# An eight-core hybrid block whose repeated rows, doubled tables and half a mask no longer come by DMA, with one sum moved ahead on GpSimd and a front of six pieces

## The edit

- `rows` carries only the 64 weights of the index keys' norm (128 x 64 instead of 128 x 704). The weights of the `q`, `kv` and HGRN norms come as seven columns of `cols`, one weight per partition, and are applied behind the transposes: on ScalarE's copies `cqT`, `ckvT` and `olatT`, and in the copy `oaT`, which moves from ScalarE to VectorE and takes the factor 0.5. The second `silu` product (line 1356) goes. VectorE's norms of `cq` and `lat` become `tensor_scalar` and no longer wait for `rows`.
- The rotary tables hold each cosine and sine once (half the bytes of `rope_k` and `rope_q`); `rotate` reads the cosine twice and takes the minus sign as an operand.
- `mask` comes for 64 partitions; ScalarE copies it to the other 64.
- `const` is the identity alone; GpSimd makes `fold` from it late.
- `final_rows` comes as two rows, and a new step `fin` on TensorE spreads them over 64 partitions each in a bank, from which VectorE multiplies.
- On GpSimd `xq` is made after half 3 instead of after half 4, and `rsqrt` stands ahead of half 5.
- The front comes in six pieces instead of eight, starting with four chunks of weights and two of `x`.

```diff
-             [("down", 0), ("uT", GROUPS - 1)] + [("down", g) for g in range(1, GROUPS)] + [("yss",)])
+             [("down", 0), ("fin",), ("uT", GROUPS - 1)] + [("down", g) for g in range(1, GROUPS)] + [("yss",)])
-FRONT = (("w", 0, 2), ("x", 0, 1), ("x", 1, 2), ("w", 2, 4), ("x", 2, 4), ("w", 4, 8), ("x", 4, 6), ("x", 6, 8))
+FRONT = (("w", 0, 4), ("x", 0, 2), ("x", 2, 4), ("w", 4, 8), ("x", 4, 6), ("x", 6, 8))
...
-                    sp.dma_start(cst[:], const).then_inc(ident_in, 16)
+                    sp.dma_start(ident, const).then_inc(ident_in, 16)
-                    sp.dma_start(causal[:], mask).then_inc(masks_in, 16)
+                    sp.dma_start(causal[0:Q, :], mask).then_inc(masks_in, 16)
-                    sp.dma_start(final_row[:], final_rows).then_inc(final_in, 16)
+                    sp.dma_start(final_row[0:Q + 1:Q, :], final_rows).then_inc(final_in, 16)
...
             link(pool.memset(minus_half, -0.5))
-            split(2)
+            split(1)
             pool.wait_ge(x_lo_made, KT)
             pool.tensor_tensor(xq[:], x_hi[:, :, 0:Q].bitcast(f32), x_lo[:, :, 0:Q].bitcast(f32), ALU.add).then_inc(xq_made, 1)
             split(1)
             taken(pool, ("ms",))
             rsqrt(x_rs, x_ms).then_inc(x_rstd, 1)
-            split(2)
+            split(3)
...
+            pool.wait_ge(ident_in, 16)
+            for n in range(2):
+                pool.tensor_tensor(fold[:, n * Q:(n + 1) * Q], ident[:, 0:Q], ident[:, Q:P], ALU.add).then_inc(fold_made, 1)
             pool.wait_ge(y_mean, 1)
...
+                elif name == "fin":
+                    pe.wait_ge(one_set, 1)
+                    pe.wait_ge(final_in, 16)
+                    free(step)
+                    for side in range(2):
+                        at = slice(side * Q, side * Q + 1)
+                        last = pe.matmul(bank_of(step)[side * Q:(side + 1) * Q, :], one[at, 0:1].to_broadcast([1, Q]),
+                                         final_row[at, :], start=True, stop=True)
+                    filled(last, step)
...
-            copy(cqT[:], ("cqT",), bank_of(("cqT",))[:, 0:2 * Q].rearrange("p (n t) -> p n t", n=2))
+            full(act, ("cqT",))
+            for n in range(QL // P):
+                last = act.activation(cqT[:, n, :], bank_of(("cqT",))[:, n * Q:(n + 1) * Q], ACT.Copy,
+                                      scale=col[:, V_Q + n:V_Q + n + 1])
+            take(last, ("cqT",))
-            copy(ckvT[:], ("ckvT",))
+            copy(ckvT[:], ("ckvT",), scale=col[:, V_KV:V_KV + 1])
...
+            act.wait_ge(masks_in, 32)
+            act.activation(causal[Q:P, :], causal[0:Q, :], ACT.Copy).then_inc(causal_made, 1)
             for t in range(TT):
                 copy(kdT[:, t, :], ("kdT", t))
...
-            copy(oaT[:], ("oaT",), bank_of(("oaT",))[:, 0:HP * P])
-            copy(olatT[:], ("pv",))
+            copy(olatT[:], ("pv",), scale=col[:, V_KV:V_KV + 1])
...
-            dve.wait_ge(rows_in, 32)
             dve.wait_ge(s_rstd, 1)
-            dve.scalar_tensor_tensor(cq[:], cq[:], s_rs[0:Q, 0:1], row[0:Q, R_Q:R_Q + QL], ALU.mult,
-                                     ALU.mult).then_inc(cq_normed, 1)
+            dve.tensor_scalar(cq[:], cq[:], s_rs[0:Q, 0:1], None, ALU.mult).then_inc(cq_normed, 1)
...
-                link(dve.tensor_tensor(t1, src, cos, ALU.mult))
-                link(dve.tensor_tensor(t2[:, :, 0:hw], src[:, :, hw:2 * hw], sin[:, :, 0:hw], ALU.mult))
-                link(dve.tensor_tensor(t2[:, :, hw:2 * hw], src[:, :, 0:hw], sin[:, :, hw:2 * hw], ALU.mult))
+                twice = lambda t: t.rearrange("p t (s c) -> p t s c", s=2)
+                link(dve.tensor_tensor(twice(t1), twice(src), cos.unsqueeze(2).to_broadcast([P, src.shape[1], 2, hw]), ALU.mult))
+                link(dve.scalar_tensor_tensor(t2[:, :, 0:hw], src[:, :, hw:2 * hw], -1.0, sin, ALU.mult, ALU.mult))
+                link(dve.tensor_tensor(t2[:, :, hw:2 * hw], src[:, :, 0:hw], sin, ALU.mult))
...
             link(dve.scalar_tensor_tensor(silu[:], tg[:], 1.0, hg[:], ALU.add, ALU.mult))
-            link(dve.scalar_tensor_tensor(silu[:], silu[:], 0.5, row[:, R_HG:R_HG + HP * P], ALU.mult, ALU.mult))
...
+            weight = col[:, V_HG:V_HG + H].unsqueeze(2).to_broadcast([P, H, Q])
+            full(dve, ("oaT",))
+            take(dve.scalar_tensor_tensor(oaT[:].rearrange("p (h t) -> p h t", t=Q),
+                                          bank_of(("oaT",))[:, 0:HP * P].rearrange("p (h t) -> p h t", t=Q), 0.5, weight,
+                                          ALU.mult, ALU.mult), ("oaT",))
...
-            dve.wait_ge(final_in, 16)
-            link(dve.tensor_tensor(res[:], h1[:], final_row[:], ALU.mult))
+            full(dve, ("fin",))
+            link(dve.tensor_tensor(res[:], h1[:], bank_of(("fin",))[:], ALU.mult))
```

More of the change, by code:

```diff
@@ L126, in filled_in @@
         return PE_ORDER.index(key + (PARTS - 1,))
+    if name == "fin":
+        return len(PE_ORDER)
     return n
@@ L223, in hybrid_block @@
     causal = place("causal", [P, T])
-    RK_AT = region(TT * 2 * QK * 4)
-    rk = place("rk", [P, TT, 2 * QK], RK_AT)
+    RK_AT = region(JH * P * 4)
+    rk = place("rk", [P, TT, QK], RK_AT)
     qaT = place("qaT", [P, JH, P], RK_AT)
-    rq = place("rq", [P, 2 * QK])
-    row = place("row", [P, N_ROWS])
+    rq = place("rq", [P, QK])
+    row = place("row", [P, IDX])
     col = place("col", [P, N_COLS])
@@ L291, in hybrid_block @@
     olatT = place("olatT", [P, JH * P], RELU_AT)
-    final_row = place("final_row", [P, N], RELU_AT + 2048)
+    final_row = place("final_row", [Q + 1, N], RELU_AT + 2048)
     WORK_AT, BIAS_AT = region(2048), region(2048)
@@ L1261, in _ @@
             dve.tensor_scalar(s_ms, s_ms, EPS, None, ALU.add).then_inc(s_mean, 1)
-            dve.wait_ge(rows_in, 32)
-            dve.wait_ge(s_rstd, 1)
-            dve.scalar_tensor_tensor(cq[:], cq[:], s_rs[0:Q, 0:1], row[0:Q, R_Q:R_Q + QL], ALU.mult,
-                                     ALU.mult).then_inc(cq_normed, 1)
-            for t in range(TT):
-                last = dve.scalar_tensor_tensor(lat[:, t, 0:LAT], lat[:, t, 0:LAT], s_rs[:, 1 + t:2 + t],
-                                                row[:, R_KV:R_KV + LAT], ALU.mult, ALU.mult)
-            last.then_inc(lat_normed, 1)
+            dve.wait_ge(s_rstd, 1)
+            dve.tensor_scalar(cq[:], cq[:], s_rs[0:Q, 0:1], None, ALU.mult).then_inc(cq_normed, 1)
+            for t in range(TT):
+                last = dve.tensor_scalar(lat[:, t, 0:LAT], lat[:, t, 0:LAT], s_rs[:, 1 + t:2 + t], None, ALU.mult)
+            last.then_inc(lat_normed, 1)
+            dve.wait_ge(rows_in, 32)
             for t in range(TT):
@@ L1485, in shape_constants @@
     s, t = np.arange(P)[:, None], np.arange(P)[None, :]
-    const = np.concatenate([s == t, s % Q == t % Q], axis=1).astype(np.float32)
+    const = (s == t).astype(np.float32)
     s, t = s[:Q], t[:, :Q]
@@ L1492, in shape_constants @@
     seen = (place[None, :] >= 0) & (place[None, :] <= own[:, None])
-    mask = np.where(np.concatenate([seen, seen]), 0.0, NEG).astype(np.float32)
+    mask = np.where(seen, 0.0, NEG).astype(np.float32)
     def table(pos):
@@ L1500, in table @@
             cos, sin = np.cos(ang), np.sin(ang)
-            out += [cos, cos, -sin, sin]
+            out += [cos, sin]
         return np.concatenate(out, axis=1).astype(np.float32)
-    rope_k = table(np.maximum(place, 0)).reshape(TT, P, 2 * QK).transpose(1, 0, 2).reshape(P, TT * 2 * QK)
+    rope_k = table(np.maximum(place, 0)).reshape(TT, P, QK).transpose(1, 0, 2).reshape(P, TT * QK)
     return const, levmask, mask, rope_k, table(np.concatenate([own, own]))
@@ L1583, in lay_out @@
                            a["mlp_norm_w"].reshape(2, KT // 2, P).transpose(1, 0, 2).reshape(KT, P),
[L1584 to L1590 removed]
+                           a["hgrn_lower_bounds"].reshape(2 * H, P), a["dsa_q_norm_w"].reshape(QL // P, P),
+                           a["dsa_kv_norm_w"].reshape(1, P),
+                           a["hgrn_out_norm_w"].reshape(HP, HP, P).transpose(1, 0, 2).reshape(H, P)]).T
+    rows = np.repeat(a["dsa_kidx_norm_w"], P, axis=0)
     shared = {"mem": a["mem"][0].T.reshape(KT, P, M).transpose(1, 0, 2).reshape(P, KT * M), "stream": weight_units(a), "uk": uk,
               "wuv": a["dsa_w_uv"][0].transpose(1, 0, 2).reshape(LAT, DH * VD), "cols": cols, "rows": rows,
[L1593 removed]
+              "final_rows": a["final_norm_w"].reshape(2, N)}
     tokens = a["x"][0]
```

31 lines of the change are left out of this document (13 added, 18 removed).

## The computation

```python
xn = rmsnorm(h, attn_norm_w); proj = xn @ w_in
hq, hf, hv, hg, cq, ckv, kr, kidx, widx, mq, gate_logits = jnp.split(proj, split_at, axis=-1)
o_a = hgrn2_mix(hq, hf, hv, lb)
o_a = rmsnorm(o_a, hgrn_out_norm_w) * silu(hg)
o_b = dsa_mix(rmsnorm(cq, dsa_q_norm_w), rmsnorm(ckv, dsa_kv_norm_w), kr, rmsnorm(kidx, dsa_kidx_norm_w), widx, ...)
o_c = mem_cross(mq, mem, mem_norm_w, w_mem_kv)
gates = sigmoid(gate_logits)
merged = gates[0] * (o_a @ w_br_hgrn) + gates[1] * (o_b @ w_br_dsa) + gates[2] * (o_c @ w_br_mem)
h = h + merged @ w_out
h = h + jnp.square(jax.nn.relu(rmsnorm(h, mlp_norm_w) @ w_mlp_up)) @ w_mlp_down
return rmsnorm(h, final_norm_w)
```

## The kernel as it stood

| what | us |
|---|---|
| three runs | 297.84, 272.96, 273.12; median 273.12 |
| the profiled execution, whole | 275.88 |
| its span, first to last instruction, slowest core (0) | 273.8 |
| spans of the other cores | 267.5 to 272.4 |
| busy on the slowest core: TensorE / VectorE / ScalarE / GpSimd | 237.1 / 113.5 / 87.1 / 61.6 |
| bytes by DMA, mean rate | 80.66 MB, 295 GB/s |

### One profiled run, no edit

The page is one execution under the profiler, slowest core; times in us unless marked ns, Lnnn a source line. Parts: engine busy times, 40 slices in busy tenths (PEclk is TensorE's granted clock), DMA queues, the critical chain, the costliest instruction groups (busy, mean ns, idle before and its releaser), DMA issues.

```text
span 273.8 us, 3343 instructions; the slowest of 8 cores (267.5 to 273.8 us)
## 1 busy us (share of the span) xinstructions
PE 237.1 (87%) x1317; PEld 137.5 (50%) x1317; DVE 113.5 (41%) x217; ACT 87.1 (32%) x163; POOL 61.6 (23%) x48
## 2 busy tenths in 40 slices
PE   0599549999999999999799999899999999965571
PEld 0378416767455646765789664655533333311120
DVE  1378300228699999998961014813100000000003
ACT  3387140652853830618044304621101011000001
POOL 0003083930681490030365720000000000000000
PEclk9999968999999999999999999999999999999998
DMA  5999999998999989479099999999999999999950
GB/s 111 273 353 298 339 330 323 327 314 300 287 294 336 294 273 306 186 266 336 17 294 300 324 333 328 354 333 332 341 350 340 332 352 330 317 308 356 328 230 38
DMA packets 13343, 80.66 MB, mean 295 GB/s; under 512 B 1616, under 2 KB 1936, under 8 KB 4624
## 3 DMA queue, kind: packets, MB, share of 16 engines
q1 hardware_dynamic: 13328, 80.45, 89.6%
HBM read 80.18 MB, written 0.26 MB: 294 GB/s over the span
## 4 chain that ended last, share of the span: by engine, by line
issue 42%; DVE 23%; PE 19%; DMA 8%; SPq 4%; POOL 2%; ACT 1%; POOLq 0%
DMA slot<-in_stream 8%; PE bank L649 5%; DVE work L1350 4%; DVE stat L1349 4%; PE bank L630 4%; PE bank L632 4%; PE bank L631 4%; DVE b L1329 2%; SPq L492 2%; DVE mn_lo L1376 2%; DVE lev L1363 2%; POOL w_lo L544 2%; DVE A L1383 1%; DVE bo L1328 1%; PE bank L679 1%
## 5 line engine op out<-in xcount | busy, mean ns | idle before, releaser
L544 POOL TENSOR_TENSOR w_lo<-slot,w_hi 128x1024 fp32r<-128x1024 f32 (+1 forms) x17 | 41.0, 2419 | 71.0 <-ACT w_hi L1006 71.0
L649 PE MATMUL bank<-slot,xq 128*64 128x512 f32 (+1 forms) x160 | 35.9, 591 | 6.9 <-POOL xq L562 6.9
L649 PE MATMUL bank<-slot,uT 128*64 128x512 f32 x128 | 30.1, 601 | 10.3 <-DMA slot<-in_stream 10.3
L548 POOL TENSOR_TENSOR stat<-stat 128x2 f32<-128x2 f32 (+3 forms) x5 | 5.6, 1112 | 118.6 <-DVE stat L1478 110.9
L649 PE MATMUL bank<-slot,hT 128*64 128x512 f32 x128 | 28.5, 595 | 0.0
L1006 ACT ACTIVATE w_hi<-slot 128x1024 fp32r<-128x1024 f32 (+1 forms) x18 | 18.4, 1043 | 27.6 <-PE bank L632 15.3
L1472 DVE SCALAR_TENSOR_TENSOR h<-bank,stat,h 128x512 f32<-128x512 f32 x1 | 0.8, 750 | 63.4 <-PE bank L649 63.4
L649 PEld LDWEIGHTS bank<-slot,uT 128*64 128x64 f32 x128 | 8.3, 136 | 30.7 <-DMA slot<-in_stream 15.5
L649 PEld LDWEIGHTS bank<-slot,xq 128*64 128x64 f32 x160 | 11.1, 144 | 24.6 <-issue 16.1
L630 PE MATMUL bank<-w_hi,x_hi 128*128 128x512 f32 (+2 forms) x64 | 22.9, 359 | 0.0
L630 PE MATMUL bank<-x_hi,w_hi 128*128 128x512 f32 x32 | 14.2, 442 | 9.8 <-DVE x_lo L1223 9.7
(11 more groups left out here) (260 smaller groups left out, 383.5 us busy)
## 6 DMA issues: line engine op xcount, KB each, us to landing
slot<-in_stream SPq DMA_DIRECT2D x67, 1024.0 KB, 17.6
xr<-in_x SPq DMA_DIRECT2D x3, 512.0 KB, 10.2
slot<-in_stream SPq DMA_DIRECT2D x2, 640.0 KB, 24.9
memr<-in_mem SPq DMA_DIRECT2D x1, 1024.0 KB, 27.1
slot<-in_stream SPq DMA_DIRECT2D x2, 488.0 KB, 11.9
slot<-in_stream SPq DMA_DIRECT2D x1, 976.0 KB, 21.3
slot<-in_stream SPq DMA_DIRECT2D x2, 256.0 KB, 6.7
xr<-in_x SPq DMA_DIRECT2D x2, 256.0 KB, 7.8
```

Of the source, the lines that this page charges most:

```text
L544: pool.tensor_tensor(lo, whole, hi.bitcast(f32), ALU.subtract).then_inc(split_done, 1)
L548: return pool.tensor_tensor(rs, ms, minus_half[:, 0:rs.shape[-1]], ALU.pow)
L649: last = pe.matmul(bank_of(key)[side * Q:(side + 1) * Q, at:at + width], lhs(n * ks + kk), w[:, ws:ws + width], start=kx == 0, stop=kx == ...
```

## A guess before measuring

VectorE's chain to the last mn_lo, set back by TensorE's wait for xq, was taken to bound the stream's restart, with the weight stream pacing after it. 7.7 + 0.2 + 0.78 = 8.7 us gave 264.4 us from 273.12, range 260.8 to 268.8.

## On the chip

Faster: a run takes 2.8% less time than it did.

The changed kernel takes 266.26 us in the median of six runs (265.05 to 266.82); the kernel before, beside it on the same chip, 273.76. The ratio is 0.972, interval 0.9685 to 0.9755: 7.5 us less. Predicted was 264.4, within 260.8 to 268.8: the sign and the range held, the sum was 1.9 us too good. Later sets of runs gave 266.68 for the changed kernel against 274.55, ratio 0.9712. In some executions the cores of one die were granted a lower clock and took some per cent longer (297.84 us is one), and all medians and ratios here leave these out. The kernel before takes 272.96 to 274.88 us from one set of runs to the next, so kernels of different sets are compared by their ratios.

A forecast was written before the change was run, and what follows sets the result against it.

The forecast's parts named there:

- `xq` as the joint: TensorE's 6.86 us wait for GpSimd's xq before the gates; making xq earlier was to start sm(1,0) 7.7 us earlier.
- Path (b): TensorE's own work from first matmul (11.7) through 21.3 us, gates 3.65 and ms 0.6, putting sm(1,0)'s start at 37.2.
- the bounds by packets and by bytes: Landing of the front's second piece: 8.1 us if time goes by packets, 12.1 if by bytes; 10.1 was taken.
- Path (a): sm(1,0)'s start by its split half: sm(1) landing at 33.3, less 0.2, plus 3.3 us for the split, 36.4.
- VectorE's own edits at 0: Norm weights moved to ScalarE's copies and rotary edits, all where VectorE waits for hf(1,1): 0 us.
- `silu`: Dropping the second product at line 1356 on VectorE's chain: between 0 and 0.46 us, 0.2 taken.
- Rival 4: More than the sum: the first scan misses GpSimd's half 8, 2.0 us more, 12.8 us in all, 260.3; chance 0.06.
- Early bytes 0: The 0.77 MB dropped ahead of the restart save nothing, since the stream is not the bound there.
- `final_rows` 0.78: Behind the restart, cutting final_rows from 0.262 MB to two 2 KB rows shortens the weight stream by 0.78 us.
- 1: TensorE's clock falls at other pauses, costing 3.4 us: 267.8, or 269.8 with the front by bytes; chance 0.10.
- 2: Only bytes count: TensorE's block does not move and 1.02 MB save 3.1 us, 270.0; chance 0.10.
- 3: The front's slow ramp goes by bytes and lasts, sm(1) lands at 46.0, 3.4 us slower, 276.5; chance 0.04.

The follow-up runs named there:

- order_only: The kernel before with only GpSimd's order changed: xq after half 3, rsqrt ahead of half 5; 266.01 us, ratio 0.9749.
- front_undone: The changed kernel with the old front of eight pieces; 265.84 us, ratio 0.9728 to the kernel before.
- norm_undone: The changed kernel with the weights of the q and kv norm back on VectorE, read from repeated rows; 266.43 us, ratio 0.9689.
- bytes_back: The changed kernel with 0.508 MB of transfers into a spare tile put back ahead of proj; 266.49 us, ratio 0.9689 to the kernel before.
- order_undone: The changed kernel with GpSimd's old order, xq behind half 4; 271.27 us, ratio 0.994 to the kernel before.
- fin_undone: The changed kernel with the final row loaded again as 128 repeated rows and no fin step; ratio 0.9728, executions of 267.13 and 267.92 us.
- half13_late: The changed kernel with GpSimd's split of half 13 held until the last mn_lo, and fold made on VectorE; 264.74 us, ratio 0.9635.
- vector_halves: The changed kernel with VectorE making w_lo of halves 8, 9, 12, 13 and fold, ScalarE copying S behind lev's exponent; 260.5 us, ratio 0.9478.

## Looking back

### Why the prediction held, point by point

- **`xq` as the joint: right.** order_only gives 7.0 of the 7.5 us. `sm(1,0)` starts 7.4 us earlier in the mean (42.76 to 35.39, both executions of each), 7.7 were forecast. Path (b) binds as said: on seven of the eight cores the gates follow `sm(0,1)`, and `sm(1,0)` the sums, without a pause.
- **The terms of (b), mis-sized against each other.** The sums with their overhead took 0.84 us at full clock too (4.50 less 3.65), not 0.6. From the first matmul to the gates it was 20.4 us (32.67 less 12.27; 20.4 in the mean too), not 21.3: that stretch holds pauses that shrink when the start is late. The forecast's first matmul at 11.7 was 12.27 on the slowest core and 10.5 in the mean; the piece landed between the bounds by packets and by bytes. But front_undone shows that this term hardly counts: 1.8 us at the first matmul are 0.2 at the gates. The sum moved the block by whatever the first matmul moved, and that step was wrong. The start came 0.6 too late and the sums took 0.25 more, the stretch between them 0.9 less: that 37.2 was met at 37.17 is luck, and 7.4 against 7.7 in the mean is the fair comparison.
- **The fixed time of a DMA.** The estimate from the Trainium skill, "DMA: Bandwidth & Descriptors", Anatomy of one DMA, put two pieces of 0.5 MB at 7.6 us; the second landed at 1.65 + 9.0 = 10.7 on the slowest core, at 8.8 in the mean. The rows of before had bounded it better.
- **Path (a)** was placed at 36.4 on the grounds that `sm(1)` would land as before. It landed at 30.0 on the slowest core, so this path never came near. Much of that is the choice of core: core 0 of the profile of before got these weights late. In the mean over the cores ScalarE takes them up at 31.6 us before and at 30.2 after, and 30.2 + 3.3 is still 1.9 us short of `sm(1,0)`.
- **VectorE's own edits at 0: wrong by +0.55.** They were called hidden by the wait for `hf(1,1)`. They are, but finishing early changes what lies beside what: the memory's additions now fall together with GpSimd's forget gates (norm_undone).
- **`silu`: mis-sized.** 0.2 was taken between 0 and 0.46; from the last scan to the last `mn_lo` it is 48.69 before and 48.22 to 48.24 after, the full 0.46. Of the two cases that the prediction named, the better one came: VectorE now gets its first piece of `lev` in ahead of half 12 (109.97 and 110.11), and the second piece is held in the first one's place. The six take as long as before (4.76 and 4.75 us).

```profile
110.42 2.46 DVE L1382 TENSOR_TENSOR lev<-bo 128x256 f32<-128x256 f32 x1
```

- **`mn_lo` as 5.35 us of work.** The end of the chain came out right because the 2.1 us of hold in it stayed in both kernels. Rival 4 looked for holds at the scan and at `lev` alone; the third `mn_lo` of before, 2.58 us, shows the one that it missed.
- **Early bytes 0: right in the time, nearly used up in the slack.** bytes_back costs nothing at `mn_lo`. But of the 9.3 us by which `hv(0,0)` was early the block's move took 7.4: with the old bytes and the new order (order_only) ScalarE waits for these weights on six cores, up to 1.5 us, and in bytes_back up to 3.2. What was called hidden stayed so because VectorE does not wait for that half. Under the old order an earlier landing of `sm(1)` did count (order_undone).
- **`final_rows` 0.78: not shown.** The stream of fin_undone points to it, that of order_only against it, and the spread covers both.
- **The tail at 0: wrong by +0.4.** `fold` on GpSimd was called free since its waits end long before the norm. The pair of additions is free; the program's end is 0.33 us later (half13_late), between two semaphore instructions that wait for nobody else.
- **The sum.** 7.4 at the joint, -0.55, +0.46 and -0.4 make 6.9, and with the 0.78 that are open 7.7, where 7.5 were measured. Against the 8.7 forecast, 0.3 are missing at the joint, 0.55 at the additions and 0.4 in the tail, and 0.26 came back at `silu`. Of the 1.9 us between 264.4 and 266.26, 0.6 are the base: the forecast started from 273.12, and the kernel before took 273.76.
- **Rivals.** 1 fell: the clock stays at 1.00 until the last matmuls, on all eight cores of both executions. 2 fell: the block moved. 3 fell: 257 GB/s from 5 to 11 us, 414 from 11 to 16. 4 did not happen in the change, but its mechanism is real and was worth 6 us (vector_halves, with `fold`).

### What to carry to other kernels

Where one engine must make something small for the next matmuls and stands behind a slow transfer, move it ahead of that transfer's work first; here all the other edits together brought 1.7 us while that wait stood, and nothing that the time could show once it was gone. And when a VectorE instruction is longer in one place than the same form is in another, look at what GpSimd runs in that moment before you call it work: here a split that VectorE did itself, in 1.22 us, removed a hold of some 2.1. Test a "gate" by moving only that gate: a restart 12.6 us earlier bought nothing, since it made TensorE late.
